# Smaller steps around a mixer's states: quadrant products, pairwise head roots and a moved modulation part

**Profile.** One profiled execution on the slowest core, in us unless ns is written; L12 is line 12 of the kernel. 1 busy time (PEld: TensorE's weight loads), 2 busy tenths in 40 slices (PEclk: granted clock), 3 DMA queues, 4 the chain that ended last, 5 costly groups with the idle time before them and its releaser, 6 DMA issues.

```text
span 2907.3 us, 29832 instructions
## 1 busy us (share of the span) xinstructions
PE 2617.1 (90%) x12477; PEld 1819.0 (63%) x12477; DVE 622.4 (21%) x1328; ACT 442.0 (15%) x761; POOL 43.9 (2%) x55
## 2 busy tenths in 40 slices
PE   8999899999999999999999999898889998655656
PEld 7887688888888878888876563333334755212212
DVE  2011321013011241103134651211113153000002
ACT  1001310013002320003223520000002132000001
POOL 0000000000000001000000100000000000000000
PEclk9999999999999999999999999999999999788878
DMA  9447584465447477444422248999997216999997
GB/s 306 151 153 236 178 281 146 158 199 183 154 152 244 154 235 194 151 153 137 150 88 81 73 144 351 421 421 422 422 422 277 103 44 249 421 421 422 422 422 303
DMA packets 278241, 700.92 MB, mean 241 GB/s; under 512 B 16696, under 2 KB 200168, under 8 KB 230952
## 3 DMA queue, kind: packets, MB, share of 16 engines
q1 hardware_dynamic: 271088, 686.99, 64.0%
q10 hardware_dynamic: 4944, 8.07, 0.9%
q0 software_dynamic: 2112, 4.46, 0.8%
HBM read 695.30 MB, written 4.06 MB: 241 GB/s over the span
## 4 chain that ended last, share of the span: by engine, by line
PE 74%; DMA 19%; DVE 4%; issue 1%; SPq 1%; ACT 1%; ACTq 0%; DVEq 0%
PE bank L539 73%; DMA ring<-moe_w 19%; PE bank L548 2%; SPq L2948 1%; DVE AR L1568 0%; DVE AR L1571 0%; ACT AR L2384 0%; DVE AR L1580 0%; DVE H L1571 0%; DVE XC L1574 0%; DMA cst<-const 0%; DVE AR L1574 0%; DVE AR L1961 0%; ACT L2384 0%; DMA AR<-vec 0%
## 5 line engine op out<-in xcount | busy, mean ns | idle before, releaser
L539 PE MATMUL bank<-H,ring 128*128 128x256 f32 (+1 forms) x5120 | 1149.7, 385 | 20.0 <-ACT H L2384 8.1
L539 PEld LDWEIGHTS bank<-H,ring 128*128 128x128 f32 (+1 forms) x5120 | 969.2, 190 | 188.6 <-issue 47.1
L539 PE MATMUL bank<-ring,AR 128*32 128x512 f32 (+1 forms) x2832 | 548.4, 702 | 204.8 <-DMA ring<-moe_w 197.6
L539 PEld LDWEIGHTS bank<-ring,AR 128*32 128x32 f32 (+1 forms) x2832 | 175.3, 140 | 560.1 <-issue 546.5
L539 PE MATMUL bank<-AR,ring 128*128 128x256 f32 (+2 forms) x1504 | 333.5, 380 | 5.1 <-DVE AR L1580 5.1
L539 PE MATMUL bank<-AR 128*128 128x256 f32 (+14 forms) x1184 | 309.2, 434 | 18.8 <-DVE AR L2287 6.5
L539 PEld LDWEIGHTS bank<-AR,ring 128*128 128x128 f32 (+2 forms) x1504 | 283.8, 189 | 47.9 <-DVE AR L1580 5.6
L2384 ACT ACTIVATE AR<-bank 128x512 f32<-128x512 f32 (+3 forms) x195 | 114.6, 590 | 1224.3 <-PE bank L539 815.9
L1568 DVE TENSOR_TENSOR AR<-bank,AR 128x512 f32<-128x512 f32 (+2 forms) x105 | 72.3, 689 | 831.4 <-PE bank L539 789.9
L539 PEld LDWEIGHTS bank<-AR 128*128 128x128 f32 (+7 forms) x1184 | 169.2, 186 | 118.1 <-issue 84.3
L2384 ACT ACTIVATE AR<-AR 128x512 f32<-128x512 f32 (+6 forms) x157 | 97.3, 643 | 869.3 <-DVE AR L1568 788.2
(11 more groups left out here) (124 smaller groups left out, 656.2 us busy)
## 6 DMA issues: line engine op xcount, KB each, us to landing
ring<-moe_w SPq DMA_DIRECT2D x368, 1024.0 KB, 15.6
ring<-ffn_w SPq DMA_DIRECT2D x132, 1024.0 KB, 5.4
ring<-ada_w SPq DMA_DIRECT2D x48, 1024.0 KB, 5.2
ring<-m_w_in SPq DMA_DIRECT2D x26, 1024.0 KB, 10.1
ring<-even_w_in SPq DMA_DIRECT2D x24, 1024.0 KB, 5.1
AR<-moe_w SPq DMA_DIRECT2D x18, 512.0 KB, 6.9
ring<-m_w_out SPq DMA_DIRECT2D x8, 1024.0 KB, 9.2
ring<-ple_gate SPq DMA_DIRECT2D x8, 1024.0 KB, 5.1
```

The costliest lines, as they stand in the source:

```text
L539: ins = pe.matmul(o, lhsT, rhs, start=start, stop=stop, skip_group_check=True)
```

**Timings so far.**

| | before |
|---|---|
| median of 3 runs | 2910.47 us (2908.63 to 2910.87) |
| the profiled execution's own time | 2909.43 us |
| its span | 2907.3 us |
| TensorE busy | 2617.1 us, 90% |
| VectorE busy | 622.4 us, 21% |
| ScalarE busy | 442.0 us, 15% |
| HBM traffic over the span | 241 GB/s |
| chain of waits: TensorE / DMA / VectorE | 74% / 19% / 4% |

**Computes.**

```python
def mixer_gla_rglru(h, w_in, ..., w_out):
    q, k, v, g, lr, xr, xg = jnp.split(h @ w_in, MIX0_SPLITS, axis=-1)
    log_f = jax.nn.log_sigmoid(lr @ gla_gate_up + gla_gate_bias) / GLA_GATE_TEMP
    o = chunk_end_gated_linear_attention(q * GLA_DK ** -0.5, k, v, log_f)   # 4 heads, K 64, V 128
    o = rmsnorm(o, gla_head_norm).reshape(b, s, GLA_V) * jax.nn.silu(g)
    y = rg_lru(causal_depthwise_conv(xr, conv_w, conv_b), ...) * jax.nn.gelu(xg)
    return jnp.concatenate([o, y], axis=-1) @ w_out

# chunk_end_gated_linear_attention, 4 chunks of 64 positions:
def step(state, xs):
    q_c, k_c, v_c, g_c = xs
    state = g_c[..., None] * state + jnp.einsum('bchk,bchv->bhkv', k_c, v_c)
    return state, jnp.einsum('bchk,bhkv->bchv', q_c, state)

# second block
mods = jnp.split(silu_c @ ada_w[l] + ada_b[l], 6, axis=-1)    # 2 layers x 6 parts of 1024 columns
```

**Modification.** The chunk products of keys and values go from one product of 128 x 256 for two heads, of which the diagonal halves are used, to products of 64 x 128 that hold just these halves, each at its own partitions and columns of the bank. So VectorE takes a state for all 128 partitions in one operation. One part of the modulation moves from ahead of the second feed-forward to behind the key-value products. The head roots and the normed heads of both mixers are made by pairs of tiles, and the output projection waits for each pair. (The loads of the modulation weights move with the part.)

```diff
-        PART_GROUPS = (0, 2, 3, 5, 6, 7, 9)
+        PART_GROUPS = (0, 2, 4, 6, 7, 9)
...
             def feed_forward(f):
-                if f == 1:
-                    modulation(6, 7)
...
-            def out_projection(name, ready):
+            def out_projection(name, ready, pairs):
...
                 for half in range(2):
-                    pe.wait_ge(ready, half + 1)
...
+                                if c == 0 and j == 0 and k in pairs:
+                                    pe.wait_ge(ready, pairs.index(k) + 1)
...
                     for j in range(2):
-                        for r, b in zip((0, CH), bs):
-                            mm(bank[b][:, j * S:(j + 1) * S], KTOK0[r:r + CH, t, j * P:(j + 1) * P],
-                               V0[r:r + CH, t, j * S:(j + 1) * S], j == 0, True, full[b] if j == 1 else None)
+                        for g in range(2):
+                            for r, b in zip((0, CH), bs):
+                                mm(bank[b][64 * g:64 * g + 64, j * P:(j + 1) * P],
+                                   KTOK0[r:r + CH, t, j * P + 64 * g:j * P + 64 * g + 64],
+                                   V0[r:r + CH, t, j * S + g * P:j * S + (g + 1) * P], j == 0, True,
+                                   full[b] if j == 1 and g == 1 else None)
+                modulation(6, 7)
...
-                out_projection("mix0", sig("y0_ready"))
+                out_projection("mix0", sig("y0_ready"), (0, 2, 4))
...
-                out_projection("mix1", sig("y1_ready"))
+                out_projection("mix1", sig("y1_ready"), (0, 2, 4, 6))
...
-                if f == 1:
-                    modulation()
...
-                    for j in range(2):
-                        for r in (0, 64):
-                            o = ST0[r:r + 64, 2 * c + j, :]
-                            kv = bank[b][r:r + 64, j * S + 2 * r:j * S + 2 * r + P]
-                            if c == 0:
-                                ins = dve.tensor_copy(o, kv)
-                            else:
-                                ins = stt(o, ST0[r:r + 64, 2 * c - 2 + j, :], TOT0[r:r + 64, j * NCH + c:j * NCH + c + 1],
-                                          kv, ALU.mult, ALU.add)
+                    if c == 0:
+                        ins = dve.tensor_copy(ST0[:, 0:2, :], bank[b][:, 0:S].rearrange("p (j n) -> p j n", j=2))
+                    else:
+                        for j in range(2):
+                            ins = stt(ST0[:, 2 * c + j, :], ST0[:, 2 * c - 2 + j, :], TOT0[:, j * NCH + c:j * NCH + c + 1],
+                                      bank[b][:, j * P:(j + 1) * P], ALU.mult, ALU.add)
...
-                dve.wait_ge(sig("ostd0"), 1)
-                step(tt(O0, O0, ORS0, ALU.mult))
                 emptied(dve, "xg1")
-                stt(H[:, 0:4, 0:S], O0, column("gla_head_norm"), G0, ALU.mult, ALU.mult).then_inc(sig("y0_ready"), 1)
+                for n in range(2):
+                    pair = slice(2 * n, 2 * n + 2)
+                    dve.wait_ge(sig("ostd0"), n + 1)
+                    step(tt(O0[:, pair, :], O0[:, pair, :], ORS0[:, pair, :], ALU.mult))
+                    stt(H[:, pair, 0:S], O0[:, pair, :], column("gla_head_norm"), G0[:, pair, :],
+                        ALU.mult, ALU.mult).then_inc(sig("y0_ready"), 1)
...
-                f(ORS0, ORS0, ACT.Exp, scale=-0.5).then_inc(sig("ostd0"), 1)
+                for pair in (slice(0, 2), slice(2, 4)):
+                    f(ORS0[:, pair, :], ORS0[:, pair, :], ACT.Exp, scale=-0.5).then_inc(sig("ostd0"), 1)
...
-            for _ in range(3):
+            for _ in range(4):
                 modulation()
             output(T["m0_w_out"])
```

More of the change, by code:

```diff
@@ L1880, in mixer1 @@
                 emptied(dve, "g1.3")
[L1881 to L1884, removed]
+                for n in range(4):
+                    pair = slice(2 * n, 2 * n + 2)
+                    dve.wait_ge(sig("ostd1"), n + 1)
+                    step(tt(T1[:, pair, :], T1[:, pair, :], KK1[:, pair, :], ALU.mult))
+                    stt(H[:, pair, 0:S], T1[:, pair, :], column("hgrn_head_norm"), G1[:, pair, :],
                         ALU.mult, ALU.mult).then_inc(sig("y1_ready"), 1)
@@ L2588, in mixer1 @@
                     emptied(act, f"on1.{g}")
-                for half in (slice(0, 4), slice(4, 8)):
-                    f(KK1[:, half, :], KK1[:, half, :], ACT.Exp, scale=-0.5).then_inc(sig("ostd1"), 1)
+                for n in range(4):
+                    pair = slice(2 * n, 2 * n + 2)
+                    f(KK1[:, pair, :], KK1[:, pair, :], ACT.Exp, scale=-0.5).then_inc(sig("ostd1"), 1)
             def ple(l, after):
```

**Outcome.** The kernel needs nearly the same time, 0.35% less.

| | before | after |
|---|---|---|
| median | 2910.47 us (5 runs, 2907.09 to 2912.22) | 2898.68 us (5 runs, 2898.56 to 2900.66) |
| ratio | 1 | 0.9965, 95% interval 0.9954 to 0.9976 |
| the profiled execution's own time | 2909.43 us | 2900.66 us |
| its span | 2907.3 us | 2898.5 us |
| TensorE / VectorE / ScalarE busy | 2617.1 / 622.4 / 442.0 us | 2613.8 / 618.5 / 442.3 us |

The kernel became faster by 0.35%. The spans differ by 8.8 us, the medians by 11.8: the profiled execution of after was the slowest of its five.

What follows compares the result with a forecast made beforehand. TensorE was taken to bound the kernel up to the expert layers. Terms 4.5 + 1.5 + 2 + 2.5 = 10.5 us, some expected back as waits, so 10 us off: 2900.5 us, range 2895.5 to 2906.

Steps and rivals of the forecast that it cites:

- The first gap: TensorE's 4.78 us idle before the state readings: fewer state steps and the moved modulation part at full clock save 4.5 us.
- The roots by pairs: Ahead of the first mixer's output projection: halved root work before the first tiles takes 1.5 us from the 2.29 us gap.
- The clock behind that gap: Output projection: two remaining waits of about half a microsecond are too short to lower the clock, giving back 2 us.
- The second feed-forward: Ahead of it 3.64 us of modulation go, a wait of about 1.1 us for scaled input appears; net 2.5 us.
- The second mixer: Its output already waits for nothing, so making its heads by pairs brings nothing.
- The danger that was named: Late output weights in the projection and a clock lowered by the uncovered feed-forward gap: 2913 us; chance of slower 0.03.

Runs made afterwards that it cites:

- the larger set of runs of the kernel before: 27 runs of the unchanged kernel before, made beside the four follow-up experiments on one chip; median 2909.05 us.

**Why the prediction was right.**

The forecast was a time 10 us lower, from four terms that add up to 10.5 us in the stretch between the first mixer's key-value products and the second feed-forward. The stretch became 10.45 us shorter and the time 11.8 us lower (10.4 against the larger set of runs of the kernel before). The main cause: VectorE's chain through the four chunk states no longer leaves TensorE idle for 4.78 us, nor its clock at the lower level (0.50 granted) for the 7 us behind. This took 5.44 us, of which 3.27 are the clock and 2.17 the earlier start of the products that read the states. With the states' part alone the kernel took 2905.0 us, with the modulation part moved alone 2903.4, with both 2898.7, with the heads by pairs alone 2907.2, and 2909.1 before. The whole change took 2898.7 in the first comparison, beside 2910.5 before.

Term by term:

- **The first gap, forecast 4.5 us, measured 5.44.** Half as many state steps (1.89 us for six, 4.36 for twelve) and the moved part in the gap let the readings start at the full clock; 32 readings took 2.00 us and not 3.58, the next part 3.64 and not 5.33. Both were forecast within 0.2 us. The miss is the start of the readings, forecast 1.1 us sooner and measured 2.17 (4.61 us behind the first key-value product, 6.78 before): the quadrant products were said to cost TensorE what the old ones did, and they cost half, 1.10 us where the old ones took 2.00. The old products computed 128 x 256 of which only the diagonal halves were used; the new ones compute these halves, and the four quadrants have their own rows and columns of the array. The Trainium skill, "TensorEngine Tiling (Array Packing)", section "Tiling Modes", lists 64x64 as four independent tiles that work in parallel; the trace agrees, half the time for the same number of input columns in twice as many products.
- **The roots by pairs, forecast 1.5 us, measured 1.38.** The gap of 2.29 us became waits of 0.49 and 0.20. The first wait is this short in part because a wait of 0.36 us for modulation weights stands ahead of it; with the pairs alone, where nothing waits for weights, it was 0.91 and the projection started the same 1.38 us sooner behind the norm sums.
- **The clock behind that gap, forecast 2 us, measured 1.19.** This term was mis-sized: a fallen clock cost the projection's 128 products 1.7 us (29.58 against 27.89 at the full clock), and of these the waits inside the projection took part back: it lasted 28.33 us with the pairs, with the clock at 1.00.
- **The second feed-forward, forecast 2.5 us, measured 2.44.** The part of 3.57 us left, and 1.13 us of waiting for the scaled input came in its place.
- **The second mixer, forecast nothing, measured nothing**: 52.99 and 53.02 us.

The misses, 0.9 us too little in the first term and 0.8 too much in the third, offset each other; the closeness of the sum is partly luck. The danger that was named, output weights that come late, did not come about: TensorE waited 0.36 us for a DMA, for the weights of a modulation part, and that part was done before the first heads were. The transfers had become tight all the same, with a DMA share of 1.09 over the projection. Nor did the uncovered wait of 1.13 us ahead of the feed-forward lower the clock: its 32 input products took 7.14 us.

What each part is worth depends on the others. The quadrant products and whole-tile states alone took 5.44 us off the stretch and the moved part alone 5.66, both together 9.51 and not 11.10, since either one relieves the same gap: the first by its length, the second by work that keeps the clock up (alone it took 3.27 us there with not a microsecond off the state chain). With both in place the pairs took 0.94 us off the stretch in the traces and nothing measurable off the time, but the kernels with and without them ran in different comparisons, each with an interval of over 3 us to either side, so the times can't show a microsecond or two. Alone they took 2.64 us behind the norm sums, half of it clock. What they are worth hence hangs on whether the clock falls behind the gap of 2 us that they close. In the one trace without them, of the fastest run, it did not; where it falls, the projection takes 1.6 us more (29.48 against 27.89), and the pairs would be worth 0.94 + 1.6, about 2.5 us, an estimate. Why the clock stayed up there is open.

**What to carry to other kernels.**

Where the engine that sets the time waits for a short chain on another, count the chain's steps before their size: a step on half the partitions cost as much here as one on all (0.36 and 0.32 us). Price a gap of TensorE at its length plus what the lower clock costs the work behind it, and look for independent work that can stand in it; where that work was must then be checked for a wait that it hid. When two parts of a change act on one gap, their gains do not add, and only a run with both tells what is left for the second.

**What the runs showed of the hardware.**

How long TensorE idled did not by itself tell whether the clock fell. Ahead of the third feed-forward all six kernels have the same wait of 1.93 us. Behind it the 32 input products took 8.83 us in four of the traces and 7.15 and 7.14 us in the two others, the one with the part moved alone and the one without the pairs; the code there is the same. From the whole change and from the run without the pairs:

```profile
656.64 8.83 PE L539 MATMUL bank<-H,ring 128*128 128x256 f32 x32 [1.93 <-DVE H L1574]
```

```profile
655.89 7.14 PE L539 MATMUL bank<-H,ring 128*128 128x256 f32 x32 [1.93 <-DVE H L1573]
```

The same holds at other places that no edit touches. In the second block 16 products stand behind a wait of 3.05 us. From the kernel before and from the run without the pairs:

```profile
1573.54 5.38 PE L539 MATMUL bank<-H,ring 128*128 128x256 f32 x16 [3.05 <-DVE H L1568]
```

```profile
1562.16 3.69 PE L539 MATMUL bank<-H,ring 128*128 128x256 f32 x16 [3.05 <-DVE H L1570]
```

Counted over the six traces, from the constants at the start of the work to 1600 us, with all idle stretches of over 0.4 us:

| idle ahead (us) | clock fell behind it |
|---|---|
| 0.4 to 1.7 | never |
| 1.92 to 2.04: the constants, the states alone, the projection without the pairs, the third feed-forward | in 7 of 12 cases |
| 2.24 to 2.25, further on in the second block | in 1 of 6 |
| 2.29, ahead of the first projection | in 3 of 3 |
| 2.93, start of the second block | in 6 of 6 |
| 3.05, further on in the second block | in 4 of 6 |
| 4.78, ahead of the state readings | in 2 of 2 |

So about 1.7 us come and go at such a place without any edit, and this would account for a part of the scatter of a few microseconds between the runs of one kernel. The mean granted clocks fit: with the pairs alone, the two runs of 2902.0 and 2902.7 us had 0.962 and 0.963, the eight of 2906.1 to 2910.2 us had 0.960 or 0.961. The Trainium skill, "TensorE: Matmul & The Clock Gate", section "Why this matters for your kernels", advises against idle gaps of more than about 3 us between bursts of products. The traces agree that such gaps cost clock, but not on the length: the clock fell behind gaps of 1.92 to 2.93 us too, and behind the one of 3.05 us it stood in two traces.
